# One encoder layer on one core: the first pair's plain products first, and the choice of the first three tiles' experts moved into the attention

## The chip, the cores and the metric

The kernel runs on one core of a Trainium2 chip. The metric is device time in microseconds of one execution; all times below are us unless marked ns. A core has TensorE (matrix products and transposes into eight PSUM banks), VectorE, ScalarE, GpSimd and SyncE. Each works through its own instruction list in order and waits on semaphores; transfers are issued from the lists of SyncE, ScalarE and GpSimd. TensorE runs at one of two granted clock levels, 1.2 or 2.4 GHz.

## What is computed

One inference step of an encoder layer over 512 prompt frames and 64 frames of a running stream (576 tokens, width 1024): a norm, one input projection split among three mixers (band attention, gated linear attention "GLA", a state-space mixer "SSD" with a short convolution), an output projection, a residual, a second norm, and a mixture of 16 gated experts in 4 groups, of which each token uses two of one group.

```python
h = rms_norm(x, norm1_w)
proj = h @ w_in                     # q,k,v | GLA q,k,v,gate,og | z, xBC, dt
xbc = causal_depthwise_conv(proj_xbc, conv_w, conv_b); silu
mixed = concat(band_attention(q, k, v), gla(...), ssd(...))
x = x + mixed @ w_out
h2 = rms_norm(x, norm2_w)
g = argmax(h2 @ w_rg + b_rg)        # the group of each token
top_v, top_i = top_k((h2 @ w_re + b_re)[group g], 2)
gate = softmax(top_v) * p_group     # two experts of the group
y = sum_e gate[e] * (silu(h2 @ w_gate[e]) * (h2 @ w_up[e])) @ w_down[e]
x = rms_norm(x + y, final_norm_w)
```

## The kernel before

Tokens lie in five tiles of 128, 128, 128, 128 and 64 rows (NT = 5). All five engines' lists are written out by hand, so the order of the code is the order of the work. PSUM banks are handed over by two counts: `fill(key, b)` on TensorE waits until the earlier user of bank b has freed it, `done` marks it full, and the reader's `free` releases it; `drained(engine, key)` waits for that release.

**The first pair.** After the first norm, VectorE puts the transposed and scaled input into hT. The projections of the convolution's input (pairs "xa" and "xb", two blocks of 128 columns each) and of GLA's q and k (pair "bb") are made by a scheme of seven products for a 2 x 2 block product instead of eight (`seven_products`, line 592). Product 1 and product 2 use hT and the weights as they are; products 5, 6, 3 and 7 use sums of weights, which GpSimd makes, and 5, 6, 7 and 4 use sums of tokens, which VectorE makes (`token_sum`, line 1976). Each product is 8 matmuls of 288 columns. Products 1, 6, 7 and 4 accumulate in one bank, the partial sums being read out between them; ScalarE copies some of them to their place (`place7`, line 1585), and VectorE adds the others (`add7`, line 2019). In the list of VectorE the level masks of GLA and small work on dt and on the bias table stand between the token sums and the first add. Then the convolution follows on VectorE, with a tanh on ScalarE (line 1668).

**The end of attention.** The attention loop counts heads, n = 0 to 43. A tile's later steps ride behind it: `steps_behind(n)` gives pairs (tile, step) with step = n - 10 - 8 x tile. Steps 2 to 4 and 6 to 8 are the output projection `out_proj` (line 945), 5 and 9 the residual on VectorE (line 2307), 10 the square sum on ScalarE, 11 the norm, 12 and 14 the two halves of the transposition `turn_h2` (line 956), 16 the router's `logits` (line 967), 17 their copy. Tile 3's projection ends in the loop; tile 4's is `out_proj_last` (line 929).

**The experts.** A pass handles 128 slots in four segments of 32, each segment of one expert; there are 12 passes. Slots come from counts: VectorE chooses the experts (`first_picks`, `second_picks`, lines 2388 to 2424), TensorE counts earlier tokens with the same choice (`places`, lines 998 to 1002), VectorE compares the places with slot numbers (`mark_slots`, line 2462), TensorE turns these one-hot marks into token numbers (`expert_ids`, line 1016), VectorE writes them (`slot_tokens`, lines 2484 to 2491), and GpSimd gathers the rows from memory (`gather`, line 1443). Pass 0 uses only the first three tiles (FIRST = 3), so that it can begin before the last two tiles are routed. A pass is `expert_in` (line 1035), `expert_up` (line 1053, eight steps), the product of both halves on VectorE (`hide`, line 2551), `expert_turn` (line 1061), `expert_down` (line 1076) and a scatter-add of the result. Gate and up weights have six places and down weights six; SyncE loads the next expert when a place is free, in the order LOADS. After pass 0's gather it waits for that gather before the downs of the third and fourth expert, and for the second gather before the gate and up weights of the fifth and sixth.

Before the change, the choice for the first three tiles stands behind the attention loop on VectorE, after `norm2` of tile 3; the gather of pass 0 follows it, and `expert_in(0)` stands behind the logits of tile 4.

Of the kernel before, what the change touches and what calls it, by code (L numbers as in the profile page):

```python
# [25 lines left out]
P = 128  # L26


def encoder_layer(nc, ins, outs):
# [50 lines left out]
    with ExitStack() as ctx:  # L80
# [127 lines left out]
        onehot0, _, e2 = sb("first_slot_one_hot", [P, FIRST, P], BF16, at=e2)  # L208
# [21 lines left out]
        gu3, _, e = sb("gate_up_3", [P, 2 * KD * FE], at=qT_at)  # L230
        assert e <= V_at
# [95 lines left out]
        ORDER7 = (1, 5, 6, 3, 7, 2, 4)  # L327
# [105 lines left out]
        LAST_WO_FROM = 2  # L433

# [66 lines left out]
        def _(pe):  # L501
# [90 lines left out]
            def seven_products(p):  # L592
# [8 lines left out]
                for n in ORDER7:  # L601
# [16 lines left out]
            seven_products("bb")  # L618
# [351 lines left out]
            for n in range(HEADS):  # L970
                p, second = divmod(n, 2)
                if not second and p < NT * PAIRS:
                    scores(p)
                if not second and 1 <= p <= NT * PAIRS:
                    weigh(p - 1)
                if second and 1 <= p <= NT * PAIRS:
                    values(p - 1)
                for i, step in steps_behind(n):
                    if i < NT - 1 and step in WO_PARTS:
                        out_proj(i, WO_PARTS[step])  # L980
                    if step in (12, 14):
                        turn_h2(i, (step - 12) // 2)
                    if step == 16:
                        logits(i)
                meanwhile(2 if n < 12 else 1)
                if n == 11:
                    meanwhile_until(("v", NT - 1))
                    spare[0] = (2, 2)
            assert wo_k[NT - 2] == 2 * KD and all(key in dict(behind) for key in fills if key[0] in ("ogz", "q", "k", "v", "kn"))

            def places(part, lo, hi):
# [11 lines left out]
                done(last, ("pos", part))  # L1003

# [105 lines left out]
            expert_down(0, (1,))  # L1110
# [65 lines left out]
        def _(sp):  # L1176
# [134 lines left out]
        def _(pool):  # L1311
# [115 lines left out]
            for i in range(NT - 1):  # L1427
                if i == FIRST:
                    filled(pool, ("ao", NT - 1))
                    g.memset(xg[:, :, :], 0.0).then_inc(S("rows_cleared"), 1)  # L1430
                inv_rms(A_MS + i, A_RS + i, 1, ROWS[i], "norm2_mean", i + 1, "norm2_rms")
# [30 lines left out]
            inv_rms(A_MS + NT - 1, A_RS + NT - 1, 1, ROWS[NT - 1], "norm2_mean", NT, "norm2_rms")  # L1462
# [46 lines left out]
        def _(act):  # L1509
# [75 lines left out]
            def place7(p, n):  # L1585

                o = full(act, ("pair", p, n))
                block, half = {1: (0, 0), 5: (1, 1), 6: (0, 1), 4: (1, 0)}[n]
# [350 lines left out]
        def _(dve):  # L1939
# [117 lines left out]
            for n in (3, 7, 2):  # L2057
                add7("xa", n)
# [624 lines left out]
```

## Time and profile before

| what | us |
|---|---|
| median of 3 runs (lowest, highest) | 564.97 (564.86, 565.44) |
| the profiled execution | 566.21 |
| its span, first to last instruction | 564.6 |
| TensorE busy | 529.1 |
| VectorE busy | 284.4 |
| ScalarE busy | 161.9 |
| GpSimd busy | 118.7 |
| transfers | 98.10 MB |

PE is TensorE's matmuls, PEld its weight loads, DVE is VectorE, ACT ScalarE, POOL GpSimd, SP SyncE. In the page's rows of 40 slices a digit is the busy share of a slice of 14.1 us in tenths; PEclk is the granted share of 2.4 GHz. A row of the timeline is start, length, engine, line, operation, tiles, shapes and count, and in brackets the idle time before it with what ended it. The times of matmuls are modelled at their ends, so a row's length includes its pipeline.

### The profile page before, as it was taken

To read this page: it belongs to the slowest core of one execution; us is meant where nothing else is said; L and a number is where in the kernel's file an instruction comes from. 1 tells how busy PE (TensorE), PEld (TensorE's weight loads), DVE (VectorE), ACT (ScalarE), POOL (GpSimd) and SP (SyncE) were. 2 spreads that over 40 slices of the span, in tenths; PEclk is the share of its full clock that TensorE was granted. 3 is DMA by queue.
4 is the path that set the end of the run, shared out by engine and by line. 5 is a ranking of instruction groups with operands and counts; after the bars stand their busy time and mean duration, and the time that the engine had idled before them with its cause. 6 is when DMAs were issued, how large, how long until landed. Compare 5 with 4: busy or idle time off the path is not lost.

```text
span 564.6 us, 8749 instructions
## 1 busy us (share of the span) xinstructions
PE 529.1 (94%) x3196; PEld 292.7 (52%) x3196; DVE 284.4 (50%) x828; ACT 161.9 (29%) x441; POOL 118.7 (21%) x145
## 2 busy tenths in 40 slices
PE   2979999999999999999999999996999999999982
PEld 2857764556888876444555556554333333333320
DVE  1396863787777654434455564364552232312127
ACT  5412253333333221234444343212101121111213
POOL 4374002434232321100000000101121222221113
PEclk9989999999999999999999999995899999999997
DMA  8920019004003000580655020656399999999464
GB/s 297 360 60 3 0 24 385 3 1 150 1 2 114 37 2 3 193 319 19 230 176 173 2 113 37 197 233 223 111 412 379 390 374 375 374 370 334 111 193 171
DMA packets 38319, 98.10 MB, mean 174 GB/s; under 512 B 8703, under 2 KB 10930, under 8 KB 38246
## 3 DMA queue, kind: packets, MB, share of 16 engines
q1 hardware_dynamic: 30392, 78.25, 37.7%
q0 software_dynamic: 3984, 11.48, 7.9%
q10 hardware_dynamic: 3902, 7.82, 3.9%
q8 instruction: 26, 0.43, 0.3%
q14 instruction: 15, 0.12, 0.1%
HBM read 84.99 MB, written 16.55 MB: 180 GB/s over the span
## 4 chain that ended last, share of the span: by engine, by line
PE 88%; DVE 4%; issue 1%; ACT 1%; POOL 0%; DVEq 0%; POOLq 0%; ACTq 0%
PE bank L1053 16%; PE bank L654 12%; PE bank L945 10%; PE bank L1076 8%; PE bank L607 8%; PE bank L669 5%; PE bank L640 5%; PE bank L743 3%; PE bank L890 2%; PE bank L909 2%; PE bank L1035 2%; PE bank L873 2%; PE bank L929 1%; PE bank L967 1%; PE bank L541 1%
## 5 line engine op out<-in xcount | busy, mean ns | idle before, releaser
L1053 PE MATMUL bank<-gate_up,expert_xT 128*32 128x512 f32 x384 | 74.6, 621 | 0.0
L654 PE MATMUL bank<-hT,weight_ring 128*128 128x288 f32 x256 | 70.5, 412 | 0.0
L1053 PE MATMUL bank<-weight_ring,expert_xT 128*32 128x512 f32 x384 | 67.5, 603 | 0.7 <-issue 0.7
L945 PE MATMUL bank<-weight_ring,mixT 128*128 128x512 f32 x128 | 60.0, 602 | 0.0
L1349 POOL TENSOR_TENSOR small<-small 128x1 f32<-128x1 f32 (+5 forms) x25 | 19.9, 796 | 174.2 <-DVE small L1952 174.2
L654 PEld LDWEIGHTS bank<-hT,weight_ring 128*128 128x128 f32 x256 | 46.9, 190 | 12.0 <-issue 1.5
L1076 PE MATMUL bank<-down,expert_hiddenT 128*32 128x512 f32 x312 | 43.8, 596 | 0.9 <-ACT expert_hiddenT L1873 0.9
L1053 PEld LDWEIGHTS bank<-weight_ring,expert_xT 128*32 128x32 f32 x384 | 16.8, 111 | 34.9 <-issue 33.5
L945 PEld LDWEIGHTS bank<-weight_ring,mixT 128*128 128x128 f32 x128 | 22.5, 190 | 21.2 <-issue 20.6
L2551 DVE TENSOR_TENSOR expert_hidden<-bank,expert_silu 128x256 f32<-128x256 f32 x12 | 5.1, 425 | 55.7 <-ACT expert_silu L1867 55.7
L1393 POOL TENSOR_TENSOR gla_q_decayed<-gla_q_blocks,gla_exponents 128x256 f32<-128x256 f32 (+1 forms) x34 | 25.0, 742 | 38.7 <-ACT gla_exponents L1702 28.4
L1867 ACT ACTIVATE expert_silu<-bank 128x256 f32<-128x256 f32 x12 | 4.6, 384 | 98.0 <-PE bank L1053 98.0
L1453 POOL DMA_INDIRECT x_rows<-expert_y,router_index x11 | 19.9, 1813 | 52.5 <-DVE expert_y L2568 43.4
L640 PE MATMUL bank<-weight_ring,hT 128*128 128x512 f32 x64 | 30.3, 596 | 0.6 <-ACT gla_kT L1591 0.6
L669 PE MATMUL bank<-weight_ring,hT 128*128 128x512 f32 x64 | 30.3, 604 | 0.0
L1443 POOL DMA_INDIRECT expert_x<-h_rows,router_index x12 | 12.5, 1041 | 81.3 <-PE bank L1035 41.5
L2165 DVE COPY_PREDICATED gla_scores<-level_masks,bank 128x256 f32<-128x256 uint8 (+1 forms) x34 | 16.6, 488 | 24.7 <-PE bank L743 24.6
L2344 DVE TENSOR_TENSOR bank<-bank,att_bias 128x256 f32<-128x256 f32 (+1 forms) x32 | 12.6, 394 | 31.8 <-PE bank L873 31.8
L1053 PEld LDWEIGHTS bank<-gate_up,expert_xT 128*32 128x32 f32 x384 | 18.4, 113 | 17.5 <-issue 17.3
L2568 DVE TENSOR_SCALAR expert_y<-bank,slot_weight 128x512 f32<-128x512 f32 x12 | 9.0, 750 | 35.9 <-PE bank L1076 35.9
L1796 ACT ACTIVATE att_pT<-bank 128x128 f32<-128x128 f32 (+3 forms) x40 | 14.4, 401 | 34.7 <-PE bank L890 34.7
L1803 ACT ACTIVATE att_p<-bank,small 128x128 f32<-128x128 f32 (+4 forms) x40 | 21.0, 527 | 7.5 <-DVE small L2345 7.0
(381 smaller groups left out, 925.2 us busy)
## 6 DMA issues: line engine op xcount, KB each, us to landing
down<-in_exp_w_down SPq DMA_DIRECT2D x13, 1024.0 KB, 21.0
weight_ring<-in_w_in SPq DMA_DIRECT2D x5, 2048.0 KB, 10.2
gate_up<-in_exp_w_gate SPq DMA_DIRECT2D x16, 512.0 KB, 13.5
gate_up<-in_exp_w_up SPq DMA_DIRECT2D x16, 512.0 KB, 14.3
weight_ring<-in_exp_w_gate SPq DMA_DIRECT2D x16, 512.0 KB, 13.7
weight_ring<-in_exp_w_up SPq DMA_DIRECT2D x16, 512.0 KB, 15.5
weight_ring<-in_w_out SPq DMA_DIRECT2D x2, 2048.0 KB, 7.7
down_ring<-in_exp_w_down SPq DMA_DIRECT2D x3, 1024.0 KB, 21.2
```

The lines of the kernel that those rows point to most:

```text
L607: last = mm(o[:, 0:HALF], w[:, k], moving[:, k], start=(k == 0 and n in BEGIN7), stop=(k == KD // 2 - 1), skip_group_check=n not in BEGIN7)
L640: last = mm(o[0:ROWS[i], :], hT[:, k, T0[i]:T0[i] + ROWS[i]], w[:, k, :], start=(k == 0), stop=(k == KD - 1))
L654: last = mm(o[:, 0:HALF], w[:, k, j * P:(j + 1) * P], hT[:, k, half], start=(k == 0), stop=(k == KD - 1))
L669: last = mm(o[0:ROWS[i], :], hT[:, k, T0[i]:T0[i] + ROWS[i]], w[:, k, :], start=(k == 0), stop=(k == KD - 1))
L743: last = mm(o[0:r, 0:HB * r // 2], kE[:, c % 2, 0:r], qE[:, c % 2, :, 0:r // 2], start=True, stop=True)
L945: last = mm(bank[3][0:ROWS[i], 0:512], mixT[:, k, T0[i]:T0[i] + ROWS[i]], ring(G_WO0 + hf, 512)[:, k, :], start=(k == 0), stop=(k == KD - 1))
L1053: last = mm(o[t, :], xgT[:, q % 2, k, t], w[:, k], start=(k == 0), stop=(k == KD - 1))
L1076: last = mm(o[t, :], hidT[:, q % 2, j, t], w[:, j * D + hf * 512:j * D + (hf + 1) * 512], start=(j == 0), stop=(j == FE // P - 1))
L1349: g.tensor_tensor(small[0:rows, out:out + n], small[0:rows, col:col + n], small[0:rows, A_MH:A_MH + n], ALU.pow).then_inc(S(sem), 1)
L1393: g.tensor_tensor(qE[:, c % 2, :, 0:r // 2].rearrange("p h (n m) -> p h n m", m=m), later(qbd[:, :, 0:r], m), e_.unsqueeze(1).broadcast_to ...
L1453: g.indirect_dma_start(out=x1_d, out_offset=index, in_=ye[:, q % YBUF, :], in_offset=None, bounds_check=TOK - 1, oob_is_err=False, compute ...
L1803: free(a(Pm[0:r, h, 0:nk], bank[4 + h][0:r, 0:nk], ACT.Exp, bias=small[0:r, A_NM + (p % 2) * 2 + h:A_NM + (p % 2) * 2 + h + 1], accum_out= ...
```

## The change

- **First pair.** For "xa" the order of products becomes 2, 1, 5, 6, 3, 7, then the transposes of the gate's low-rank part (`gla_gate`), then 4. TensorE no longer waits for all four token sums ahead of the first product; it waits for hT, and ahead of products 5, 6 and 4 for the first 1, 3 and 4 sums. ScalarE copies product 2, and VectorE adds product 1. On VectorE the add of product 1, the table and the dt work come ahead of the masks, and the adds of 3 and 7 stand between the masks.
- **Choice of experts.** In the loop at n = 40 (FIRST_TURN) TensorE turns the second half of tile 2 ahead of tile 3's projection and takes its logits behind it; at n = 41 come the counts of pass 0. VectorE chooses the experts of the first three tiles at n = 41 and writes places and marks at n = 42.
- **Pass 0.** `expert_ids(0)` stands behind two parts of `out_proj_last`, `expert_in(0)` behind the turn of tile 3, and `expert_up(0)` is spread over turn and logits of tile 4 and the counts of pass 1. `expert_down(0)` comes whole behind `expert_turn(0)`; its two halves stood apart before. On VectorE `hide(0)` moves ahead of the token weights. On GpSimd the inverse root of tile 3's norm moves behind the gather of pass 0. On ScalarE the copies of pass 0's turned rows are shared with VectorE.
- **Loads.** The gate and up weights of the fifth expert no longer wait for the second gather.

```diff
+        ORDER7 = {"xa": (2, 1, 5, 6, 3, 7, 4), "xb": (1, 5, 6, 3, 7, 2, 4), "bb": (1, 5, 6, 3, 7, 2, 4)}
+        TOKENS7 = {5: 1, 6: 3, 4: 4}
+        FIRST_TURN = 10 + HA * (FIRST - 1) + 14
...
                     o = fill(("pair", p, n), b)
+                    if p == "xa" and n in TOKENS7:
+                        pe.wait_ge(S("token_sums"), TOKENS7[n])
...
-            pe.wait_ge(S("token_sums"), 4)
-            seven_products("xa")
+            for i in range(NT):
+                drained(pe, ("xT", i, 0))
+                drained(pe, ("xT", i, 1))
+            seven_products("xa", ORDER7["xa"][:-1])
             gla_gate()
-            seven_products("xb")
+            seven_products("xa", ORDER7["xa"][-1:])
+            seven_products("xb", ORDER7["xb"])
...
+                if n == FIRST_TURN:
+                    turn_h2(FIRST - 1, 1)
                 for i, step in steps_behind(n):
                     if i < NT - 1 and step in WO_PARTS:
                         out_proj(i, WO_PARTS[step])
-                    if step in (12, 14):
+                    if step == 12 or step == 14 and n != FIRST_TURN:
                         turn_h2(i, (step - 12) // 2)
-                    if step == 16:
+                    if step == 16 and i < FIRST - 1:
                         logits(i)
+                if n == FIRST_TURN:
+                    logits(FIRST - 1)
+                if n == FIRST_TURN + 1:
+                    places(0, 0, FIRST)
...
-            out_proj_last(0, 4)
+            out_proj_last(0, 2)
+            expert_ids(0)
+            out_proj_last(2, KD - 2)
             turn_h2(NT - 2, 0)
             turn_h2(NT - 2, 1)
-            out_proj_last(4, 2)
-            places(0, 0, FIRST)
-            out_proj_last(6, 2)
-            expert_ids(0)
+            expert_in(0)
             logits(NT - 2)
+            expert_up(0, 0, 2)
             turn_h2(NT - 1, 0)
             turn_h2(NT - 1, 1)
+            expert_up(0, 2, 3)
             logits(NT - 1)
-            expert_in(0)
-            expert_up(0, 0, 1)
+            expert_up(0, 3, 7)
             places(1, FIRST, NT)
-            expert_up(0, 1, 3)
+            expert_up(0, 7, KD)
             expert_ids(1)
-            expert_up(0, 3, 5)
+            expert_turn(0)
+            expert_down(0)
             expert_ids(2)
-            expert_up(0, 5, KD)
-            expert_turn(0)
             expert_in(1)
-            expert_down(0, (0,))
             expert_weights(0)
             expert_weights(1)
             expert_up(1, 0, 4)
...
             expert_in(2)
-            expert_down(0, (1,))
...
                 load_down(LOADS[n])
+            load_gate_up(LOADS[4])
             sp.wait_ge(S("xg1_in"), 16)
-            for n in (4, 5):
-                load_gate_up(LOADS[n])
+            load_gate_up(LOADS[5])
...
             gather(0)
-            inv_rms(A_MS + NT - 1, A_RS + NT - 1, 1, ROWS[NT - 1], "norm2_mean", NT, "norm2_rms")
+            for i in range(FIRST, NT):
+                inv_rms(A_MS + i, A_RS + i, 1, ROWS[i], "norm2_mean", i + 1, "norm2_rms")
...
+                if n == FIRST_TURN:
+                    h2_half(FIRST - 1)
+                if n == FIRST_TURN + 1:
+                    take_logits(FIRST - 1)
+                    first_picks(0, FIRST)
+                    second_picks(0, FIRST)
                 for i, step in steps_behind(n):
                     r = ROWS[i]
                     if step == 0:
                         att_out(i)
+                    if (i, step) == (NT - 1, 0):
+                        places(0, 0, FIRST)
+                        mark_slots(0)
...
+            slot_tokens(0)
             norm2(NT - 2)
-            first_picks(0, FIRST)
-            second_picks(0, FIRST)
-            h2_half(NT - 2)
-            places(0, 0, FIRST)
-            dve.wait_ge(S("h2_out1"), 16 * (NT // 2))
-            mark_slots(0)
+            shifts()
             residual_last()
-            slot_tokens(0)
+            h2_half(NT - 2)
+            place_x2(0)
             dve.wait_ge(S("norm2_sq"), NT)
             mean(A_SSQ + NT - 1, A_MS + NT - 1, 1, DEC, D, "norm2_mean")
+            scale2(NT - 1)
             take_logits(NT - 2)
-            scale2(NT - 1)
             h2_half(NT - 1)
-            shifts()
...
             mark_slots(1)
             slot_tokens(1)
+            hide(0)
             mark_slots(2)
...
-            hide(0)
             slot_weights(0)
```

## Rows read from the trace of the kernel before

**Rows 1.** The page: busy time by engine, then granted clock and transfers in slices
```profile
PE 529.1 (94%) x3196; PEld 292.7 (52%) x3196; DVE 284.4 (50%) x828; ACT 161.9 (29%) x441; POOL 118.7 (21%) x145
...
PEclk9989999999999999999999999995899999999997
DMA  8920019004003000580655020656399999999464
```

**Rows 2.** TensorE's waits: waiting line, what ended it, us in total, times, longest
```profile
PE bank L956 <- DVE h L2329: 4.4, 1, 4.4
PE bank L607 <- DVE token_sum L1977: 3.3, 1, 3.3
```

**Rows 3.** Stretches: length, busy us and count by engine, granted clock, transfer share, GB/s
```profile
382.44:399.50 17.06, 12.97 (x83) 6.68 (x87) 8.38 (x39) 3.49 (x7) 1.33 (x2) 0.50 0.52 174
...
53.26:67.04 13.78, 13.78 (x58) 10.56 (x57) 11.03 (x22) 3.29 (x9) 1.81 (x2) 1.00 0.00 1
37.17:52.68 15.51, 15.51 (x58) 11.80 (x59) 10.54 (x35) 1.90 (x8) 5.89 (x5) 0.89 0.01 2
...
380.86:408.29 27.43, 20.72 (x155) 9.62 (x155) 12.90 (x61) 6.11 (x13) 3.78 (x4) 0.69 0.52 163
...
404.00:406.00 2.00, 1.22 (x10) 1.13 (x10) 0.42 (x1) 0.96 (x3) 0.00 (x0) 1.00 0.79 215
```

**Rows 4.** Timeline of VectorE around the first pair
```profile
34.77 2.30 DVE L1977 TENSOR_TENSOR token_sum<-hT,token_sums 128x1152 f32<-128x1152 f32 x1
...
46.11 0.17 DVE L2017 TENSOR_SCALAR dt_work<-dt_work 128x20 f32<-128x20 f32 x1
...
51.81 1.40 DVE L2098 TENSOR_SCALAR conv_sum<-conv_in,params_T 128x579 f32<-128x579 f32 x1 [0.52 <-DVE conv_in L2034]
```

**Rows 5.** Timeline at the end of attention: residual, tile 4's projection, the choice
```profile
368.58 0.69 DVE L2307 TENSOR_TENSOR x<-x,bank 128x512 f32<-128x512 f32 x1 [4.05 <-PE bank L945]
...
370.16 3.65 PE L929 MATMUL bank<-weight_ring,mixT 128*64 128x512 f32 x16
...
372.57 0.21 DVE L2388 TENSOR_REDUCE router<-router_logits 128x15 f32<-128x60 f32 x1
...
375.63 0.21 DVE L2424 TENSOR_TENSOR picked<-router 128x48 bf16<-128x48 f32 x1
```

**Rows 6.** Timeline around the stop for the last norm
```profile
379.01 1.38 DVE L2315 TENSOR_TENSOR x<-x,bank 64x512 f32<-64x512 f32 x2 [0.47 <-PE bank L929]
...
382.04 1.14 POOL L1443 DMA_INDIRECT expert_x<-h_rows,router_index  x1 [10.71 <-DVE router_index L2491]
...
383.90 1.27 DVE L2329 SCALAR_TENSOR_TENSOR h<-x,small,norm_b 64x1024 f32<-64x1024 f32 x1 [2.01 <-issue]
...
386.91 1.87 PE L967 MATMUL bank<-router_w,h2T 128*64 128x20 f32 x16 [0.56 <-ACT h2T L1838]
```

**Rows 7.** Timeline of passes 0 and 1, and pass 2's expert_up
```profile
391.93 0.19 DVE L2424 TENSOR_TENSOR picked<-router 128x32 bf16<-128x32 f32 x1
...
395.35 0.89 DVE L2462 TENSOR_TENSOR slot_one_hot<-slot_iota,place_or_none 128x320 bf16<-128x320 f32 x2
...
403.64 0.29 DVE L2543 CAST token_parts_and_weights<-router 128x80 bf16<-128x80 f32 x1
...
405.05 1.04 PE L1035 MATMUL bank<-ident,expert_x 128*128 128x128 f32 x8
406.02 0.62 PE L1076 MATMUL bank<-down,expert_hiddenT 128*32 128x512 f32 x1
...
407.88 0.25 PE L1026 MATMUL bank<-token_parts_and_weights,first_slot_one_hot 128*128 128x48 bf16 x3
...
419.72 7.07 PE L1053 MATMUL bank<-gate_up,expert_xT 128*32 128x512 f32 x64
```

**Rows 8.** SyncE's longest wait for a gather; the gathers' time to landing
```profile
SPq L1262 <- DMA expert_x<-h_rows,router_index: 21.5, 1, 21.5
...
DMA to landing us min/median/max: 4.2/7.2/8.4
```

More of the change, by code:

```diff
@@ L600, in seven_products @@
                            4: (chain, second[:, FAR], xs4[:, :, :])}
-                for n in ORDER7:
+                for n in numbers:
                     b, w, moving = factors[n]
                     o = fill(("pair", p, n), b)
+                    if p == "xa" and n in TOKENS7:
+                        pe.wait_ge(S("token_sums"), TOKENS7[n])
                     if n in SUMS7:
@@ L968, in logits @@
                 done(last, ("lg", i))
[L970 to L980, printed above, removed]
-                    if step in (12, 14):
-                        turn_h2(i, (step - 12) // 2)
-                    if step == 16:
[L984 to L989, printed above, removed]
             def places(part, lo, hi):
@@ L1003, in places @@
                 done(last, ("pos", part))
+            for n in range(HEADS):
+                p, second = divmod(n, 2)
+                if not second and p < NT * PAIRS:
+                    scores(p)
+                if not second and 1 <= p <= NT * PAIRS:
+                    weigh(p - 1)
+                if second and 1 <= p <= NT * PAIRS:
+                    values(p - 1)
+                if n == FIRST_TURN:
+                    turn_h2(FIRST - 1, 1)
+                for i, step in steps_behind(n):
+                    if i < NT - 1 and step in WO_PARTS:
+                        out_proj(i, WO_PARTS[step])
+                    if step == 12 or step == 14 and n != FIRST_TURN:
+                        turn_h2(i, (step - 12) // 2)
+                    if step == 16 and i < FIRST - 1:
+                        logits(i)
+                if n == FIRST_TURN:
+                    logits(FIRST - 1)
+                if n == FIRST_TURN + 1:
+                    places(0, 0, FIRST)
+                meanwhile(2 if n < 12 else 1)
+                if n == 11:
+                    meanwhile_until(("v", NT - 1))
+                    spare[0] = (2, 2)
+            assert wo_k[NT - 2] == 2 * KD and all(key in dict(behind) for key in fills if key[0] in ("ogz", "q", "k", "v", "kn"))
             TILES = [slice(t * SHARE, (t + 1) * SHARE) for t in range(P // SHARE)]
@@ L1825, in _, with place_all_x, norm2_squares @@
                              ("h2T", i, 0))
-            for i in range(FIRST, NT):
+            def place_all_x(q):
+                for hf in range(2):
+                    full(act, ("xgT", q, hf))
+                    free(a(xgT[:, q, 4 * hf:4 * hf + 4, :], bank[hf][:, :].rearrange("p (k c) -> p k c", k=4), ACT.Copy),
+                         ("xgT", q, hf))
+            def norm2_squares(i):
                 r = ROWS[i]
@@ L1839, in _ @@
                      ("h2T", i, 0))
-            def place_all_x(q):
-                for hf in range(2):
-                    full(act, ("xgT", q, hf))
-                    free(a(xgT[:, q, 4 * hf:4 * hf + 4, :], bank[hf][:, :].rearrange("p (k c) -> p k c", k=4), ACT.Copy),
-                         ("xgT", q, hf))
-            place_all_x(0)
+            norm2_squares(NT - 2)
+            store_h2(NT - 2)
+            h2_first_half(NT - 2)
+            norm2_squares(NT - 1)
+            full(act, ("xgT", 0, 0))
+            free(a(xgT[:, 0, 0:4, :], bank[0][:, :].rearrange("p (k c) -> p k c", k=4), ACT.Copy), ("xgT", 0, 0))
+            store_h2(NT - 1)
+            h2_first_half(NT - 1)
             def exp_of(name, n):
@@ new lines, in place_x2, with hide @@
+            def place_x2(q):
+                if q >= PASSES:
+                    return
+                o = full(dve, ("xgT", q, 1))
+                free(v.tensor_copy(xgT[:, q % 2, 4:8, :], o[:, :].rearrange("p (k c) -> p k c", k=4)), ("xgT", q, 1))
+            def hide(q):
+                if not 0 <= q < PASSES:
+                    return
+                dve.wait_ge(S("silu"), q + 1)
+                if q >= 2:
+                    filled(dve, ("hT", q - 2))
+                free(v.tensor_tensor(hid[:, q % 2, :], bank[2 + (q + 1) % 2][:, FE:2 * FE], sg[:, q % 2, :], ALU.mult), ("gu", q))
@@ L2543, in _ @@
             v.tensor_copy(part[2], R("PART")).then_inc(S("token_weights"), 1)
-            def hide(q):
-                if not 0 <= q < PASSES:
-                    return
-                dve.wait_ge(S("silu"), q + 1)
-                if q >= 2:
-                    filled(dve, ("hT", q - 2))
-                free(v.tensor_tensor(hid[:, q % 2, :], bank[2 + (q + 1) % 2][:, FE:2 * FE], sg[:, q % 2, :], ALU.mult), ("gu", q))
-            def place_x2(q):
-                if q >= PASSES:
-                    return
-                o = full(dve, ("xgT", q, 1))
-                free(v.tensor_copy(xgT[:, q % 2, 4:8, :], o[:, :].rearrange("p (k c) -> p k c", k=4)), ("xgT", q, 1))
             def place_y(d):
```

165 lines of the change are left out of this document (88 added, 77 removed).

## The prediction

> **What bounds the kernel now.** I read the page's busy shares first: TensorE works 529.1 of 564.6 us, and its clock row dips near the start, at about two thirds and at the end [rows 1]. So time is won only where TensorE stands still or runs at its lower level. The list of TensorE's waits names the two long stops that this change can touch: 3.3 us for the token sums ahead of the first pair's seven products, and 4.4 us for the last tile's norm between attention and experts [rows 2]. The table by stretches says what follows each stop. After the first (33.87 to 37.17) the granted clock is down for a while, 0.89 on the mean of the next 15.51 us, in which the first pair's 56 matmuls run; the second pair's 56 take 13.78 at the full clock [rows 3]. After the second it is at 1.2 GHz from 382.44 to 399.50, and the stretch from the end of tile 3's logits to the first matmul of pass 1 (380.86 to 408.29) lasts 27.43 us, 20.72 of them busy [rows 3].
>
> The profiled execution took 566.21 us, 1.61 more than its span and 1.24 more than the median of the runs, 564.97. The sum is a difference, made on the profiled execution and taken off the median.
>
> **Part 1, the first pair.** Products 2 and 1 read plain weights and hT, no sums. They can start when the small state transpose ends at 33.87; the 3.3 us of idling go, and with them the fall of the clock: 3.3 + (15.51 - 13.78) = 5.0 at most. What is late next is VectorE. It leaves the token sums at 37.07 and finished compare, masks, table and dt work at 46.28 [rows 4]. Now product 1, done at about 38 (33.87 + 2 x 13.78/7), is added first, and adds 3 and 7 come between the masks. So add 7 ends near 38 + 9.2 - 2.3 (three masks and small things left behind it) + 3 x 0.5 = 46.4 to 46.8. TensorE reaches product 4, which needs the bank that add 7 empties, at about 46.5, since the gate's transposes now stand between: a stall of 0.4 or none, as the compare ran beside GpSimd's weight sums and will now run alone. Another 0.7 could come one pair later, if the first tanh, queued on ScalarE ahead of the copy of xb's product 5, waits for the first convolution, which began at 51.81 [rows 4] and will begin near 49. I take **-4.6**, near the end with short stalls; the ends are -4.9 and -3.7. Later stages follow TensorE here, as VectorE waited for the next pairs' products before.
>
> **Part 2, the end of attention** (times on the old scale). Tile 2's turn, logits and choice come earlier; no matmul is added. Logits(2) would end at 365.0. (a) The choice behind it is 3.27 us of dependent VectorE steps (372.57 to 375.84 before [rows 5]); TensorE has only the last pair's values and three parts of tile 3's output projection, about 3.2 with latencies: the counts wait 0.7. The copy of the last attention result is now queued behind these steps on VectorE, but out_proj_last wants it later. (b) out_proj_last, reached at 370.9, reuses the bank that residual(3,1) empties in 0.69 us [rows 5]; the logits(2) that covered this are gone: 0.85 with latencies.
>
> Then two parts of it (8 of 16 matmuls of 3.65 us [rows 5]) end at 373.6, ids(0) at 373.9, the token numbers at 374.6, and the gather goes out at 375.6, not 382.04 [rows 6]. Its landing takes 4.3 us; TensorE has 5.5 us of out_proj_last over it, until 379.3. On GpSimd tile 3's inverse root is now queued behind the gather's 1.14 us; with the norm's 1.27 [rows 6], h2 of tile 3 comes at 378.75. No stall; if that cover fails, each us is paid. For the last norm: residual 1.38 [rows 6], square sum 1.25, root 0.8, norm 1.27 put h2 of tile 4 at 384.4, and TensorE, after turn, expert_in(0), logits(3) and two steps of expert_up(0), arrives at 385.1. So I cost that wait at nothing.
>
> **Part 3, passes 0 and 1.** Old stretch: 27.43 = 6.71 idle + 20.72 busy. At 2.4 GHz its work is about 15.0: expert_up(0) 6.9 (7.07 for pass 2), tile 4's logits and turn 2.4, two expert_in of 1.04, half a down 1.86, counts and transposes 1.8 [rows 7]. So the low clock costs 20.72 - 15.0 = 5.7, and 6.71 + 5.7 = 12.4 can be recovered. The Trainium skill (TensorE: Matmul & The Clock Gate, Terms) prices a throttled stretch at its length times the share of pulses held back. By that rule it would be an estimate of 8.5 and the sum would be 2.8 lower; the rows' 5.7 decides, since TensorE was idle or loading weights in part of the stretch.
>
> Against that stand new stops, each a VectorE chain whose cover is moved away:
> - ids(1): logits(4) ended at 388.78 [rows 6], the choice at 392.12, the marks at 396.24 with the counts waited for on TensorE in between [rows 7]. Choice 3.34, counts 0.9 and places with marks 1.9 make 6.1; TensorE has five steps of expert_up (7.07/8 each) and the counts, 5.1 to 5.3: stall 1.1 with latencies.
> - expert_turn(0): hide(0) now queues on VectorE behind slot_tokens(1): 1.2, then 0.55 for the copy of the turned rows, which expert_in(1) used to cover.
> - expert_weights(0): slot_tokens(2), ahead of the token weights on VectorE, now waits for ids(2), behind a whole expert_down(0). From there the weights, which ended at 403.93 [rows 7], need 2.9; TensorE has one expert_in: 2.0.
> - ids(5) and the copy for pass 2: the half of expert_down(0) that stood there is gone: 1.75.
>
> With (a) and (b) these are 8.15. Net of parts 2 and 3: 8.15 - 12.4 = **-4.3**; six stops good to about a third of a us each give -6 to -2.5.
>
> **The clock in the new order.** This is the unknown. From about 393.6 to 397.1, and again from 400.7 to 404.5, TensorE would work some 1 us in 3.5. Between 404 and 406 it was busy 1.22 of 2.00 us and the clock stayed at 2.4 GHz [rows 3], so the price may be 0. A fall that holds like the one from 382.44 would halve expert_down(0), expert_in(1) and half of expert_up(1), some 8 us. The two stops are nearest to the 3.3 us one at the start, which cost 1.7 in the clock [rows 3]. I take two of these, **+3.4**.
>
> Sum: 564.97 - 4.6 - 4.3 + 3.4 = **559.5 us**.
>
> **Transfers.** Two downs and the fifth expert's gate and up now load from about 380, not from 386 and 404; SyncE's queue waited 21.5 us for the first gather [rows 8]. The DMA engines are full from slice 29 to slice 37 of the page [rows 1], yet TensorE's list has no wait for a weight there. Since 2 MB leave that stretch and the rest starts 3 to 4 us earlier, I see no new one. If the second gather meets the moved load, its landing goes from 4.2 us, the best, towards 7.2, the median [rows 8]: up to 3 us, of which 0.5 is slack. The Trainium skill (DMA: Bandwidth & Descriptors, Issuing engines are not separate DMA queues) says that transfers of all issuing engines share the same 16 DMA engines and interleave. By that rule the moved load can slow the gather though it goes out from another queue.
>
> **Rivals.**
> 1. The clock holds: 564.97 - 4.6 - 4.3 = 556.1. For it: short matmuls split the stops, as at 404. Chance 0.25.
> 2. Part 1 gives little, because VectorE's masks, now between the adds, hold product 4 and all behind it: 2.5 less, 562.0. Against it: VectorE idled ahead of each later add. Chance 0.08.
> 3. The second gather lands late behind the moved load: 559.5 + 2.5 = 562.0. Against it: that load would be through by 392, the gather leaves at 396. Chance 0.05.
> 4. Slower: the clock falls at the stop before expert_turn(0) and comes back only after pass 1's expert_up, since choice, counts and token weights keep breaking the matmuls, as it stayed low for 17.06 us before [rows 3]. Each us of full-clock work done at 1.2 GHz costs one more, and it decides from 8.9 us of such work. Down 3.6, expert_in, turn and counts 2, expert_up(1) 6.9 make 12.5: 568.6. Chance 0.06.
> 5. The stops only move (12 us of new ones in place of 8): 564.2 to 565. Chance 0.06.
>
> **How the numbers follow.** My forecast has 0.5. The range starts at 555.0, below rival 1 with the best of part 1 (555.8) for stops that I sized too long, and goes up to 563.5, where the clock costs 7.4. A measurement of this kernel tells 0.2% (1.1 us) from no change: faster 0.86, same 0.07, slower 0.07.
>
> **What would show it.** Right: no idling of TensorE between 33.9 and 46, the first 56 products near 13.8 us, xb's products from about 48.7; the gather 6 us earlier against the end of attention; expert_up(0) beginning at 2.4 GHz; new waits for marks, hidden rows and token weights. Wrong: a wait for the last norm that survives, a clock that stays low through pass 1, or a wait for a weight in passes 3 to 11.

## The result, and the profile of the changed kernel

The changed kernel takes 562.91 us at the median of 15 executions (562.04 to 563.60), the kernel before 564.97 in the same series. The ratio is 0.9957 (0.9945 to 0.9968): faster by 2.1 to 2.4 us. The forecast was 559.5, 5.5 less. The sign and the range held; of the gain, less than half came.

The page of the profiled execution (span, busy time by engine, granted clock in 40 slices), as in [rows 1]:

```profile
span 561.0 us, 8753 instructions
...
PE 526.2 (94%) x3196; PEld 290.7 (52%) x3196; DVE 284.2 (51%) x829; ACT 160.5 (29%) x440; POOL 118.5 (21%) x145
...
PEclk9999999999999999999999999999799999999997
```

The dip near the start is gone, the one at two thirds is shorter. TensorE's waits (line waited at, releaser, us in total, times, longest), as in [rows 2]:

```profile
PE bank L613 <- ACT conv_in L1608: 2.3, 1, 2.3
PE bank L1076 <- DVE expert_hidden L2557: 2.1, 2, 1.1
PE bank L1041 <- DVE token_parts_and_weights L2599: 1.9, 1, 1.9
PE bank L1031 <- DVE slot_one_hot L2457: 1.8, 2, 0.9
PE bank L1091 <- ACT expert_hiddenT L1901: 1.4, 3, 0.5
...
PE bank L938 <- DVE x L2343: 0.8, 1, 0.8
...
PE bank L613 <- DVE conv_in L2032: 0.4, 1, 0.4
PE bank L987 <- DVE picked L2419: 0.2, 1, 0.2
```

Both long waits of [rows 2], 3.3 and 4.4, are gone. The wait of 2.3 us is the first new thing: it stands at the second pair's product 3, for a copy by ScalarE. The others shown are stops that the forecast had listed.

By stretches (length, busy times, granted clock, DMA share, GB/s), as in [rows 3]: the first pair with the gate's transposes up to the second pair's first product, and the one stretch at 1.2 GHz between attention and the later passes.

```profile
34.03:48.94 14.91, 14.54 (x63) 11.11 (x62) 10.63 (x27) 2.58 (x14) 6.91 (x5) 1.00 0.00 1
393.73:400.56 6.83, 6.28 (x30) 1.67 (x34) 1.60 (x8) 0.38 (x1) 1.21 (x1) 0.50 0.33 88
```

The clock holds through the first pair. It falls at the stop ahead of `expert_turn(0)`, where the forecast had put its doubt, and is back by the end of `expert_down(0)`. Before, it was low for 17.06 us there [rows 3].

Where does the wait of 2.3 us come from? The timeline between the two pairs, one engine after the other (start, length, engine, line, operation, shapes, count, idle time before it): GpSimd's sums of weights for the third pair, VectorE's last masks and first convolution, ScalarE, TensorE.

```profile
46.08 1.34 POOL L1384 TENSOR_TENSOR weight_sums_a<-weight_ring 128x512 f32<-128x512 f32 x1 [7.85 <-issue]
47.49 1.27 POOL L1384 TENSOR_TENSOR weight_sums_a<-weight_sums_a,weight_ring 128x512 f32<-128x512 f32 x1
48.84 1.27 POOL L1384 TENSOR_TENSOR weight_sums_a<-weight_ring,weight_sums_a 128x512 f32<-128x512 f32 x1
50.08 1.26 POOL L1384 TENSOR_TENSOR weight_sums_a<-weight_ring 128x512 f32<-128x512 f32 x1
...
46.76 0.74 DVE L2057 TENSOR_SCALAR level_compare<-level_compare 128x128 f32<-128x128 f32 x1
47.54 1.38 DVE L2059 TENSOR_TENSOR level_masks<-level_compare 128x128 uint8<-128x128 f32 x1
48.95 1.25 DVE L2057 TENSOR_SCALAR level_compare<-level_compare 128x128 f32<-128x128 f32 x1
50.23 1.26 DVE L2059 TENSOR_TENSOR level_masks<-level_compare 128x128 uint8<-128x128 f32 x1
51.53 0.23 DVE L2057 TENSOR_SCALAR level_compare<-level_compare 128x128 f32<-128x128 f32 x1
51.79 0.29 DVE L2059 TENSOR_TENSOR level_masks<-level_compare 128x128 uint8<-128x128 f32 x1
...
52.92 0.58 DVE L2134 TENSOR_SCALAR conv_sum<-conv_in,params_T 128x579 f32<-128x579 f32 x1 [0.17 <-issue]
...
56.11 0.69 ACT L1682 ACTIVATE conv_tanh<-conv_sum 128x579 f32<-128x579 f32 x1 [4.61 <-DVE conv_sum L2136]
56.70 0.81 ACT L1608 ACTIVATE conv_in<-bank 128x224 f32<-128x224 f32 x4
...
50.88 4.04 PE L613 MATMUL bank<-token_sums,weight_sums_b 128*128 128x288 f32 x16
57.20 2.21 PE L613 MATMUL bank<-hT,weight_sums_b 128*128 128x288 f32 x8 [2.28 <-ACT conv_in L1608]
```

A chain of four engines. Product 7 of the first pair releases GpSimd's four sums at 46. Four mask steps of VectorE, which take 0.23 and 0.29 us alone, last 0.74, 1.38, 1.25 and 1.26 beside them, each until the sum under way is done: 4.63 in place of 1.04, so 3.6 us late. So the first convolution starts at 52.92, not near 49; the first tanh, which waits for it at the head of ScalarE's list, at 56.11; the copies behind the tanh at 56.70; and product 3, whose bank they empty, at 57.20.

The Trainium skill (SBUF — State Buffer, Who interferes with whom) has this as a rule: VectorE and GpSimd share one pair of ports, and for certain steps of VectorE, those with two inputs in SBUF among them, whoever comes second is blocked for the other's whole instruction. These rows agree: 1.26 for a mask step of 0.29 beside a sum of 1.27.

How far TensorE is ahead is best read inside one trace, since the start of an execution varies by over a microsecond (the small state's transposes begin at 32.6 to 34.2 in these traces). So I take the time from those transposes (line 574 of the changed kernel) to the gate's first matmul (line 593), which stands between the second and the third pair's products. In the changed kernel:

```profile
33.77 0.33 PE L574 MATMUL bank<-ident,ssd_tmp 64*128 64x64 f32 x2
...
65.16 1.23 PE L593 MATMUL bank<-gla_lowrank,gla_w_up 16*128 16x288 f32 x4
```

This gives 31.39; in the profiled execution of before it is 33.43 (33.54 to 66.97). The lead is 2.04 us where 4.6 was forecast, and it is 2.0 still at the last scores of attention. The rest, 1.8 of the 3.8 us that the two profiled executions differ by from those transposes to the end, comes from the end of attention and the first passes.

### The profile page after: what moved, and what is told of

Read it like the earlier page. It is cut to its first block, busy times and chain, and to the rows that moved or that the text cites. A ratio compares the mean times of both kernels' runs of the same rounds, so it can differ in the third digit from the quotient of the medians.

```text
span 561.0 us, 8753 instructions
## 1 busy us (share of the span) xinstructions
PE 526.2 (94%) x3196; PEld 290.7 (52%) x3196; DVE 284.2 (51%) x829; ACT 160.5 (29%) x440; POOL 118.5 (21%) x145
## 4 chain that ended last, share of the span: by engine, by line
PE 89%; DVE 6%; issue 1%; ACT 1%; DMA 1%; SPq 0%; POOL 0%; DVEq 0%
PE bank L1068 15%; PE bank L663 12%; PE bank L954 10%; PE bank L1091 8%; PE bank L613 6%; PE bank L678 5%; PE bank L649 5%; PE bank L554 3%; PE bank L752 3%; PE bank L899 2%; PE bank L918 2%; PE bank L882 2%; PE bank L1050 2%; PE bank L545 2%; PE bank L976 1%
## 5 line engine op out<-in xcount | busy, mean ns | idle before, releaser
L1068 PE MATMUL bank<-gate_up,expert_xT 128*32 128x512 f32 x384 | 71.4, 594 | 0.6 <-issue 0.6
L1068 PE MATMUL bank<-weight_ring,expert_xT 128*32 128x512 f32 x384 | 64.3, 594 | 0.0
L1091 PE MATMUL bank<-down,expert_hiddenT 128*32 128x512 f32 x312 | 46.4, 624 | 1.4 <-ACT expert_hiddenT L1901 1.4
L1091 PE MATMUL bank<-down_ring,expert_hiddenT 128*32 128x512 f32 x72 | 24.5, 637 | 0.0
L1091 PEld LDWEIGHTS bank<-down,expert_hiddenT 128*32 128x32 f32 x312 | 11.3, 114 | 25.2 <-issue 21.9
```

Source lines behind the costliest of these rows:

```text
L1068: last = mm(o[t, :], xgT[:, q % 2, k, t], w[:, k], start=(k == 0), stop=(k == KD - 1))
L1091: last = mm(o[t, :], hidT[:, q % 2, j, t], w[:, j * D + hf * 512:j * D + (hf + 1) * 512], start=(j == 0), stop=(j == FE // P - 1))
```

## The experiments

Each ratio is to the kernel before, run beside it on the same chip. A difference between two ratios is good to about 1.5 us by their intervals, so a smaller one rests on the traces.

**The two halves of the change, each alone.** The diffs are the hunks of the change itself: in the first the order of products, `place7`, `add7` and the masks; in the second all the rest.

> The kernel before with the first pair's new order alone; attention and experts as before. As predicted: 4.6 us less than before, 560.4, if a stall of at most 0.7 us stands at the second pair. As the trace of the changed kernel suggests: the lead of 4.3 us at the second pair's first product is cut by a stall of 2.3 us at its product 3 (VectorE's first convolution and with it ScalarE's first tanh come late), so 1.8 to 2.0 less, 563.1. The fall of the granted clock at 382 to 399 us stays in both.

> The kernel before with the choice within the attention and the new order of passes 0 and 1 alone; the first pair as before. As predicted: 4.3 us gained by shorter stops and a held clock, 3.4 lost again where the clock falls at the stop before the turn of pass 0's hidden rows, so 0.9 less than before, 564.1. As the trace of the changed kernel suggests: 1.8 less, 563.2. If the two halves add up, this and the first-pair kernel together give the whole change's 2.1 us to within 0.5.

Measured: 564.03 us, ratio 0.9979 (0.9963 to 0.9994), 1.2 less than before; and 563.43, ratio 0.9974 (0.9958 to 0.9990), 1.5 less. Together 2.7, the whole change 2.4 by its ratio: the halves add up within the error. So it is the first pair that missed by far, 1.2 for 4.6; the end of attention gave 1.5 for 0.9. The first pair's trace has the wait of 2.28 at the same place, and one thing more, right behind that wait (windows):

```profile
33.52:48.43 14.91, 14.54 (x64) 11.11 (x62) 10.77 (x27) 2.58 (x14) 7.07 (x5) 1.00 0.00 1
57.98:61.39 3.41, 3.41 (x8) 2.36 (x7) 3.09 (x11) 0.69 (x1) 0.00 (x0) 0.50 0.00 0
```

Here the clock fell after the new wait as it fell after the old one: the lead is only 0.35 (33.26 to 66.34).

**GpSimd's sums moved out of the masks' way.**

```diff
                     filled(pool, ("pair", "xa", 7))
+                    pool.wait_ge(S("conv_sum"), 2)
```

> The changed kernel with GpSimd's weight sums for the third pair held until VectorE's second convolution is done; nothing else. Theory (the sums block VectorE): the four mask steps that took 0.74 to 1.38 us go back to 0.23 and 0.29, the first convolution starts near 49.3 instead of 52.9, the copy of the second pair's product 5 is no longer late, the 2.3 us wait at product 3 goes: 560.6. Rival (the collision only moves to the adds and small steps behind the second convolution, or the third pair waits for its sums): 0 to 1 us less, 562 to 562.9. Rival (the convolution itself, not the masks, is too long): the wait stays, 562.9.

**ScalarE's copies ahead of the first tanh.**

```diff
-            tanh(0)
             place7("xb", 5)
             place7("xb", 6)
+            tanh(0)
```

> The changed kernel with ScalarE's copies of the second pair's products 5 and 6 ahead of the first tanh; GpSimd and VectorE as they are. If the queue on ScalarE is the whole cause: the 2.3 us wait goes, 560.6. If VectorE is late by itself because GpSimd's sums block its masks: its adds of products 3 and 7 stand behind the second convolution and start at 61.3 as now, product 4 waits for them until 62.3 instead of starting at 63.1, so 0.9 less, 562.0, with a new wait of 1.3 us at product 4.

Measured: 561.14, ratio 0.9942 (0.9919 to 0.9966), and 561.30, ratio 0.9935 (0.9912 to 0.9959): 0.8 and 1.2 us less than the changed kernel by the ratios. With the sums held back (timeline of VectorE, then TensorE):

```profile
46.13 0.22 DVE L2058 TENSOR_SCALAR level_compare<-level_compare 128x128 f32<-128x128 f32 x1
46.38 0.29 DVE L2060 TENSOR_TENSOR level_masks<-level_compare 128x128 uint8<-128x128 f32 x1
...
48.68 0.58 DVE L2135 TENSOR_SCALAR conv_sum<-conv_in,params_T 128x579 f32<-128x579 f32 x1 [0.18 <-issue]
...
55.48 1.26 DVE L2078 TENSOR_SCALAR dt_work<-dt_work 128x20 f32<-128x20 f32 x1
...
54.13 2.10 PE L613 MATMUL bank<-hT,weight_sums_b 128*128 128x288 f32 x8
...
61.76 2.21 PE L613 MATMUL bank<-token_sum,weight_ring 128*128 128x288 f32 x8 [1.65 <-DVE conv_in L2033]
```

The masks are back at 0.22 and 0.29, the convolution starts at 48.68, and the wait at product 3 is gone: without the sums on the masks it does not arise. But they now meet the small dt steps (1.26 us for one of 0.17), the adds stand behind those, and product 4 waits 1.65. The first rival was right: the collision moved. With the copies first, the wait at product 3 is gone as well, and product 4 waits:

```profile
54.11 2.10 PE L613 MATMUL bank<-hT,weight_sums_b 128*128 128x288 f32 x8
...
61.64 2.21 PE L613 MATMUL bank<-token_sum,weight_ring 128*128 128x288 f32 x8 [1.55 <-DVE conv_in L2032]
```

Either edit alone removes the wait at product 3, so it took both: the sums on the masks, and the tanh ahead of the copies. But ScalarE's order was not all that held the pair up: VectorE is late by itself. The lead is 2.66 and 2.76.

**The adds ahead of the dt steps too.** On top of the copies first:

```diff
                 if j == 1:
+                    add7("xb", 3)
+                    add7("xb", 7)
                     dt_begin()
-                    for n in (3, 7, 2):
-                        add7("xb", n)
+                    add7("xb", 2)
```

> The kernel with ScalarE's copies ahead of the first tanh, and in addition VectorE's adds of the second pair's products 3 and 7 ahead of its seven small dt steps (59.06 to 60.61) instead of behind them. If product 4 waits (1.55 us) for VectorE alone, the adds come 1.5 us earlier, the wait is 0 to 0.1, and the lead of 4.3 us at the second pair is kept whole: 1.5 less than with the copies alone, 559.8, about 3.0 less than the changed kernel. If the wait comes back one step later (the third tanh or convolution), 0 to 0.7 less, 560.6 to 561.3.

Measured: 560.95, ratio 0.9925 (0.9904 to 0.9947), 1.8 less than the changed kernel by the ratios, not 3.0. Yet product 4 waits no more, and the lead is 4.34:

```profile
60.02 2.21 PE L613 MATMUL bank<-token_sum,weight_ring 128*128 128x288 f32 x8
```

What was missing may lie further on: in this trace the clock fell once more, at the start of pass 0's `expert_up`.

```profile
379.05:382.46 3.41, 3.41 (x24) 1.20 (x20) 0.10 (x2) 0.37 (x1) 0.00 (x0) 0.50 1.00 388
```

**The first pair alone, with both later waits cleared**, that is the first experiment with these two reorderings:

> The kernel before with the first pair's new order, ScalarE's copies ahead of the first tanh and VectorE's adds of products 3 and 7 ahead of the dt steps; the end of attention and the experts as before. This is part 1 of the prediction without the wait of 2.3 us that it had priced at 0.7. If that wait (and the fall of the clock that can follow it) is all that was wrong with part 1: the lead at the third pair is 4.3 to 4.6 and is kept to the end, 560.2 to 560.6 against 564.9. If part 1 was mis-sized in the lead itself, or loses it elsewhere before the end of attention: 561.5 to 563.5.

Measured: 562.25, ratio 0.9952 (0.9934 to 0.9970), 2.7 less than before. In the trace the lead is 4.35 (33.65 to 62.73), is 4.38 at the last scores, and the profiled execution ends 5.0 ahead of the profiled one of before. So trace and medians disagree by 2 us. That pointed at the execution of before that I had read.

**Further executions of before**, and one of the cleared first pair:

> The kernel before once more, for one look. Its profiled execution has a mean clock of 0.975 and a span of 564.6; most of its timed executions have 0.977 and 562.3 to 563.1. If the fall of the clock after the stop for the token sums (37.7 to 41.1 us) is the part that is missing in those: at 0.977 the first pair's 56 matmuls take 13.8 us here instead of 15.5, and 1.7 us of part 1's 5.0 were never there to gain in most executions. If that fall is always there: 15.5 here too, and what differs is the length of the fall at the end of attention (17.07 us, 382 to 399).

> The same kernel a second time, for the same question: at a mean clock of 0.977 the first pair's matmuls take 13.8 us (early fall missing) or 15.5 us (early fall there, the later one shorter); at 0.975 the trace is as that of before.

> The same kernel a third time, for the same question: at a mean clock of 0.977 the first pair's matmuls take 13.8 us (early fall missing) or 15.5 us (early fall there, the later one shorter); at 0.975 the trace is as that of before.

> The kernel before with the first pair's new order and both later waits cleared, once more. Its profiled execution had a clock of 0.983 and a span of 559.6, most of its timed ones 0.974 and 560.4 to 561.1. If the fall after the last norm changes in length from run to run: 4.35 us of lead up to the end of attention as before, and at a clock of 0.974 a longer stretch at 1.2 GHz from there (some 20 us instead of 13.65), 0.5 to 1.5 us of the lead lost. If the lead itself is smaller in most executions: less than 4 at the third pair.

The windows of the first pair's 56 matmuls, beside 15.51 us at 0.89 in [rows 3]. The first of the three:

```profile
37.37:53.90 16.53, 16.53 (x58) 12.47 (x59) 9.56 (x35) 1.78 (x8) 4.58 (x4) 0.83 0.01 1
```

The second:

```profile
36.71:52.23 15.52, 15.52 (x59) 11.90 (x60) 9.69 (x35) 1.98 (x9) 4.72 (x4) 0.90 0.01 2
```

The third:

```profile
36.96:50.74 13.78, 13.78 (x58) 10.72 (x59) 9.48 (x35) 1.90 (x8) 4.57 (x4) 1.00 0.01 1
```

The same kernel, the same stop (3.10 us in the first and the third), and a fall of the clock that is long, short or not there. With it the span is 566.1 and 563.7, without it 562.3. The mean clocks of the three are 0.972, 0.974 and 0.977. Of 53 timed executions of before beside these experiments, 30 have 0.977 or more, with a median of 564.4; 19 have 0.974 or 0.975, with 565.7; and 4 have 0.971 or 0.972, with 567.9. The mean clock does not say where a fall lies, so this is a reading from the four traces, with the early fall at 0.972 to 0.975 and without it at 0.977: by it the fall is missing in more than half, and the median of all 53, 564.7, is one without it. In the series of the first pair alone 13 of the 25 executions of before have the lower clocks, so the 1.2 there holds part of that fall; among those at 0.977 or more the gain is 0.7. Against the trace without it the cleared first pair is ahead by 31.54 - 29.08 = 2.5 us, and 2.7 were measured. The cleared first pair's second trace has the same 29.08 (33.29 to 62.37), so the lead is the same in both. Its timed executions have mean clocks from 0.974 to 0.983, and both of its traces are at 0.983; that the later fall is what varies in it is likely, but not shown.

**Where the clock falls in passes 0 and 1.** Idle matmuls in the three stops, into a bank that nobody reads:

```diff
+            def filler(n):
+                drained(pe, ("lg", NT - 1))
+                for _ in range(n):
+                    mm(bank[2][:, 0:P], ident[:, :], ident[:, :], start=True, stop=True)
...
+            filler(6)
             expert_ids(1)
+            filler(8)
             expert_turn(0)
             expert_down(0)
             expert_ids(2)
             expert_in(1)
+            filler(14)
             expert_weights(0)
```

> The changed kernel with idle matmuls on TensorE (128x128, some 0.12 us each, into a bank that nobody reads) in its three stops of passes 0 and 1: 6 ahead of the token numbers of pass 1 (stop 0.94), 8 ahead of the turn of pass 0's hidden rows (stop 1.09), 14 ahead of the weights of pass 0 (stop 1.85). No stop is shortened. If the idling of TensorE in these stops is what lets the clock fall: it stays at 2.4 GHz from 381 to 554, pass 0's expert_down takes 3.7 us instead of 6.3, 2.6 to 3.4 less than the changed kernel, 559.5 to 560.3. If something else of this stretch lets it fall: no difference, 562.9.

Measured: 561.85, ratio 0.9951 (0.9933 to 0.9970), 0.3 less than the changed kernel by the ratios. The size missed, since one filler takes 0.23 us and not 0.12, so that they overran the stops by some 2.6 us (0.5, 0.8 and 1.3). The last 14, in TensorE's timeline:

```profile
400.05 3.29 PE L1075 MATMUL bank<-ident 128*128 128x128 f32 x28
```

Of the cause it decides all the same (window over passes 0 and 1):

```profile
381.00:420.00 39.00, 37.13 (x362) 19.09 (x358) 20.21 (x88) 5.70 (x12) 6.28 (x5) 1.00 0.74 263
```

The clock stays at 2.4 GHz for all 39 us. `expert_down(0)` takes 3.6 us (395.19 to 398.83) where it took 6.4 (394.97 to 401.36). From the start of the turn to that of `expert_in(1)` it is 4.7 us (394.34 to 399.06) in place of 7.8 (393.81 to 401.58). It is the idling in the stops that lets the clock fall, and that cost 3.0 us in the changed kernel's trace.

**The stop at the weights.** `slot_tokens(2)` moved on VectorE from the middle of the token weights' chain to behind it:

```diff
-            slot_tokens(2)
             part = [tokw[:, :, 3 + k:3 + 3 * NE:3] for k in range(3)]
...
             v.tensor_copy(part[2], R("PART")).then_inc(S("token_weights"), 1)
+            slot_tokens(2)
```

> The changed kernel with VectorE's slot_tokens of pass 2 behind the token weights instead of ahead of them. If the stop of 1.85 us at expert_weights of pass 0 is there because that step waits for pass 2's token numbers, which stand behind a whole expert_down: the weights are done in expert_down's time and the stop goes; 1.4 to 1.9 less, 561.0 to 561.5, since the copies of pass 1's turned rows (0.5) may be next. If the weights are late by themselves, or the third gather is, no difference, 562.9.

Measured: 560.55, ratio 0.9913 (0.9892 to 0.9933), 2.5 less than the changed kernel by the ratios, more than the 1.4 to 1.9 expected. The wait of 1.9 us is gone from the list, and the next ones are small: 0.5 at `expert_up(1)`, and 0.5 at `expert_in(2)` for the third gather's rows. In this trace the fall of the clock also costs less: from `expert_down(0)` to `expert_in(1)` it is 5.4 us, where the changed kernel has 6.6. The trace also has the fall behind the first pair's new wait (57.42 to 60.83), which the changed kernel's has not.

**All three reorderings together, then with short fillers** (4 and 4, ahead of `expert_ids(1)` and `expert_turn(0)`):

> Copies first, adds ahead of the dt steps, and pass 2's slot_tokens behind the token weights, all three together. If each removes its own stop and they add: 3.0 and 1.7 less than the changed kernel, 558.2, and 1 to 1.7 less again where one fall of the clock goes with the stop at the weights. If the stops are coupled (the second gather then ends the wait at pass 1's rows), about 559.8 as with the first two alone.

> The three steps together (copies first, adds ahead of the dt steps, slot_tokens of pass 2 behind the token weights) with idle matmuls again, but short: 4 of 0.23 us each, as measured, ahead of the token numbers of pass 1 (stop 0.94) and 4 ahead of the turn of pass 0's hidden rows (stop 1.09). If those two stops let the clock fall in this kernel too (6.8 us at 1.2 GHz in its profile, 390 to 397): the clock stays at 2.4 GHz there, expert_down of pass 0 takes 3.6 us, 2.6 to 3.4 less than the three steps without them, 555.1 to 555.9. If the fall only moves to the next stop: 0 to 1 less, 557.5 to 558.5.

Measured: 558.52, ratio 0.9882 (0.9860 to 0.9905), as expected from adding; and 556.57, ratio 0.9858 (0.9836 to 0.9880), 8.0 us less than before and faster than both kernels. The clock's row of the page with the fillers:

```profile
PEclk9999999999999999999999999999999999999997
```

And two of TensorE's waits in the same kernel:

```profile
PE bank L1050 <- DMA expert_x<-h_rows,router_index: 0.9, 1, 0.9
...
PE bank L1068 <- ACT expert_xT L1915: 0.6, 1, 0.6
```

The fillers gained 1.9 by the medians and 1.4 by the ratios, whose intervals overlap, not 2.6 to 3.4. In the two traces it is 2.5, from the small state's transposes to the end (522.9 and 520.4). With the clock up, pass 2 arrives ahead of the third gather's rows: `expert_in(2)`, at 407.73, waits 0.9 for them. That costs nothing more here, since it stands in place of the 0.8 for pass 2's marks; the 0.6 for the rows' copy was there without the fillers too. What else the medians lack is not shown; four of the six timed executions have a lower mean clock (0.988 to 0.992) than the profiled one (0.994).

**The changed kernel once more.**

> The changed kernel once more, for one look at where the clock falls. If a fall of 3.41 us after the 2.3 us wait at the second pair is decided from run to run (it is in the traces of the first pair alone and of pass 2's tokens last, not in that of the changed kernel and not in that of the long fillers): it may be there this time, with a span of 562.5 to 562.9; if not, the span is near 561.0 again. The waits are the same in both.

Span 561.1, and the lead is 2.04 again (33.91 to 65.30): no fall after the wait of 2.3 in this one. In pass 0 and 1 the clock was low in two stretches (0.75 on the mean of 394.09 to 407.75) instead of one, to the same end.

## Why the forecast was right in sign and too large in size

**What failed: part 1, "I take -4.6, near the end with short stalls".** Two terms of it were mis-sized.

1. *The stall one pair later.* It was named (the first tanh ahead of the copy of product 5) and priced at 0.7, which the -4.6 leaves out and only the end of -3.7 takes in, on the ground that the first convolution "will begin near 49". It began at 52.92 and the stall was 2.28. The working had noticed that VectorE's compare had run beside GpSimd's sums and would now run alone. It had not followed GpSimd: the third pair's sums are released by product 7 of the first pair and so fall on the masks, which the change had put behind the adds. Before, the same sums fell on the first convolution, and its first step took 1.40 [rows 4], 0.58 alone; the row was there to be read. Shown by holding the sums back (masks 0.29, convolution at 48.68) and by clearing both waits (lead 4.35 over the profiled execution of before, near the 4.6).
2. *The clock's share, 15.51 - 13.78 = 1.7.* Read from one execution, which took 1.24 us more than the median; this was said, and then the whole 1.7 was taken off the median all the same. That the fall comes and goes is shown by the three further traces of before (0.83, 0.90, 1.00); that more than half of its executions are without it is read from their mean clocks.

Against an execution of before without the early fall, the changed kernel's lead at the third pair is 31.54 - 31.39 = 0.15 us; against the profiled one, with it, 2.04. And where the new wait makes the clock fall itself, as in two of the five traces with that wait, 1.7 of it is lost again. That the time lies in the range all the same is luck: its upper end stood for a dearer clock in passes 0 and 1, not for a part 1 that gives little.

**The stall of 0.4 at product 4** is there, 0.37 us, for the add that the forecast named. Rival 2 (masks hold product 4) fell: the masks did delay the work, but through the convolution and ScalarE's list, a pair later.

**Parts 2 and 3** were forecast at -4.3 + 3.4 = -0.9, and gave -1.5 by the ratio of that half alone, -1.8 in the changed kernel's trace against the profiled one of before, -1.4 against the one without the early fall. The gather of pass 0 leaves at 373.54, 8.5 us earlier than in [rows 6], and 6.7 earlier against the last scores of attention, where 6 had been forecast; the norm of the last tile costs no wait; `expert_up(0)` begins at 2.4 GHz. The stops that had been priced at 8.15 sum to 6.7: picks 0.18 (0.7 forecast), bank 3 0.78 (0.85), marks 0.94 (1.1), hidden rows 1.09 and their copy 0.47 (1.2 and 0.55), token weights 1.85 (2.0), pass 2's marks and rows 0.82 and 0.57 (1.75). A wait of 0.45 at the logits of tile 3 was not listed; with it they make 7.2. **The clock** was right in place and kind and near in size: 3.0 us for 6.83 us at 1.2 GHz, where 3.4 had been taken as two of the early falls. With these sizes the gain would be 12.4 - 7.2 - 3.0 = 2.2; why the traces have 1.4 to 1.8 stays open. The Trainium skill (TensorE: Matmul & The Clock Gate, Terms) prices a throttled stretch at its length times the share held back. For the early fall, 15.51 us at 0.89 or 3.4 us at half the clock, that is an estimate of 1.7, and the trace agrees (15.51 - 13.78). For the 6.83 us it is an estimate of 3.4, and the rows show 3.0; TensorE was busy for 6.28 of them, and half of that is 3.1.

**Transfers.** No wait for a weight shows in TensorE's list, and none for a gather: rival 3 did not come. With the short fillers it is the third gather that is late, not the second: it takes 9.4 us to land (7.1 in the changed kernel), and its rows are 0.9 late; the second takes 3.5 there.

**Rivals 1, 4 and 5.** The clock did not hold (1), and did not stay low through pass 1 (4). The stops moved, but to less than they were (5); that rival's 564.2 to 565 does not follow from its 12 us, which in place of 8.15 give 559.5 + 3.85 = 563.4.

What is not settled is why the same stop lets the clock fall in one execution and not in the next; no run here could steer that, short of filling the stop.

## What to carry to other kernels

When a step is moved, follow not only its own engine's list but also every engine that its neighbours release: here product 7 released GpSimd's sums onto VectorE's masks, and a short step beside them lasted up to a whole sum. A term that is read in one execution, a fall of the clock above all, counts toward the median only if other executions have it too, and an execution that is longer than the median is the first to doubt. Short idle matmuls in a stop can be worth as much as the stop itself, if the work behind it would run at half the clock: here 1.9 us by the medians, for two stops of 2.0 together.

## What was not expected of the hardware

A step of VectorE as small as 128x20 lasted until GpSimd's 128x512 sum under way was done, 1.26 us for 0.17. Not every step does: with the sums held back, a reciprocal of 128x20 that began beside one kept its 0.28. The fall of the clock after a stop is not a property of the kernel: after the same stop of 3.10 us it cost 2.8 us in one execution (16.53 - 13.78) and nothing in another. And idle matmuls of 0.23 us each, 4 per stop, were enough in the profiled execution to keep the clock at 2.4 GHz from the first pair to the last pass, where without them it fell in pass 0.
